# Casting layer 0's feed-forward 2 weights by GpSimd's DRAM-to-DRAM transfers, with the norm vector applied to the row tiles on VectorE

### What is the reference?

```python
D_MODEL, SEQ, DEPTH, D_FF = 1024, 4096, 2, 2816     # x: (8, 4096, 1024) float32
def swiglu(x, w_gu, w_down):                         # w_gu 1024 x 5632, w_down 2816 x 1024
    g, u = jnp.split(x @ w_gu, 2, axis=-1)
    return (jax.nn.silu(g) * u) @ w_down
def rms_norm(x, g):
    y = x * lax.rsqrt(jnp.mean(x * x, axis=-1, keepdims=True) + 1e-6)
    return y * g
for l in range(DEPTH):
    x = x + 0.5 * rms_norm(swiglu(rms_norm(x, ffn1_pre_g[l]), ffn1_w_gu[l], ffn1_w_down[l]), ffn1_post_g[l])
    proj = rms_norm(x, mix_pre_g[l]) @ w_in[l]       # RG-LRU, window attention, Conformer convolution
    ...
    x = x + rms_norm(y @ w_out[l], mix_post_g[l])
    x = x + 0.5 * rms_norm(swiglu(rms_norm(x, ffn2_pre_g[l]), ffn2_w_gu[l], ffn2_w_down[l]), ffn2_post_g[l])
```

### What does the change do?

The 34 slabs of feed-forward 2 of layer 0 are no longer staged, cast by ScalarE and stored. GpSimd issues 88 transfers (22 x 3 for gate/up, 22 for down), each from the float32 weight in DRAM to the bf16 scratch in DRAM, from unit 46 on at four fifths of a unit each, with at most six slabs outstanding; job 2 then loads its slabs from the scratch like every later job. As the slabs no longer carry the norm vector, VectorE multiplies it into the row tile in the same instruction that scales it, for feed-forward 2 of chunks 0 to 7; the vector lies, on all partitions, in the staging buffer ST[3], and background casts use ST[2] alone. The tables for MU and TAPS are written differently and hold the same values. The SBUF scratch for dynamic transfers stays at 512 bytes a partition.

```diff
--- before.py
+++ after.py
@@ -187,13 +188,10 @@
     _cv.append((u, 0, slab_key(r), "in", r))
 for e, nm in enumerate(MKEYS[:7]):
     _cv.append((24 + 5 * e, 1, (nm, 0, 0), "mx", e))
-N_EARLY = 8
 _b = 0
-for key in [(nm, 0, 0) for nm in MKEYS[7:]] + [("gu2", 0, s) for s in range(N_EARLY)]:
+for key in [(nm, 0, 0) for nm in MKEYS[7:]]:
     _cv.append((UN[2, 0] + 3 + (5 * _b) // 2, 2, key, "bg", _b))
     _b += 1
-for r in range(2 * NU + N_EARLY, 3 * NU):
-    _cv.append((slab_end(r - NRING) + 1, 0, slab_key(r), "in", r))
 _u = UN[4, 0] + 3
 for nm, cnt in (("gu1", 22), ("dn1", 12), ("mix", 11), ("gu2", 22), ("dn2", 12)):
     for s in range(cnt):
@@ -223,6 +221,16 @@
     HELD.append(_held.get(PIECES[i]))
     _held[PIECES[i]] = i
 
+GU_PARTS = ((0, 3), (3, 6), (6, 8))
+DIRECT = [("gu2", 0, _s) for _s in range(NJ)] + [("dn2", 0, _s) for _s in range(12)]
+DIRECT_PARTS = {key: 3 if key[0] == "gu2" else 1 if key[2] % 6 == 5 else 2 for key in DIRECT}
+DIRECT_SUM = {}
+for _e, _key in enumerate(DIRECT):
+    DIRECT_SUM[_key] = DIRECT_PARTS[_key] + (DIRECT_SUM[DIRECT[_e - 6]] if _e >= 6 else 0)
+DIRECT_AT = table()
+for _i, (_key, _h) in enumerate((key, h) for key in DIRECT for h in range(DIRECT_PARTS[key])):
+    DIRECT_AT[46 + (4 * _i) // 5].append((_key, _h))
+
 NEXT_OF = {}
 for i, (u, key, kind, dst) in enumerate(CV):
     if kind != "bg":
@@ -273,7 +280,7 @@
 
 
 def build():
-    assert NTAP == 62, NTAP
+    assert NTAP == 62 * NP, NTAP
     nc = bass.Bass("TRN2", target_bir_lowering=False, dynamic_dma_scratch_size=512)
     x_d = nc.dram_tensor("x", [SEQ, D], F32, kind="ExternalInput").ap()
     dr = {n: nc.dram_tensor(n, list(WSHAPES[n]), F32, kind="ExternalInput").ap() for n in WNAMES}
@@ -281,6 +288,8 @@
     xs_d = nc.dram_tensor("xs", [SEQ, D], F32, kind="Internal").ap()
     scr = {c[1]: nc.dram_tensor(f"scr_{c[1][0]}_{c[1][1]}_{c[1][2]}", [128, 2048], BF16, kind="Internal").ap()
            for c in CV}
+    for c in DIRECT:
+        scr[c] = nc.dram_tensor(f"scr_{c[0]}_{c[1]}_{c[2]}", [128, 2048], BF16, kind="Internal").ap()
 
     with ExitStack() as es:
         def sb(name, shape, dt):
@@ -386,10 +396,13 @@
                 return FW[dst % NRING][:]
             if kind == "mx":
                 return MW[dst % 3][:]
-            return ST[2 + dst % 2][:].bitcast(BF16)
+            return ST[2][:].bitcast(BF16)
 
         def cv_width(i):
-            nm, l, s = CV[i][1]
+            return key_width(CV[i][1])
+
+        def key_width(key):
+            nm, l, s = key
             return 1024 if nm in ("dn1", "dn2") and s % 6 == 5 else 2048
 
 
@@ -772,8 +787,8 @@
                     wait_slab_free(act, dst - NRING)
                 if kind == "mx" and dst >= 3:
                     wait_stored(act, CV_OF[MKEYS[dst - 3], 0, 0])
-                if kind == "bg" and i > 1 and CV[i - 2][2] == "bg":
-                    wait_stored(act, i - 2)
+                if kind == "bg" and CV[i - 1][2] == "bg":
+                    wait_stored(act, i - 1)
                 o = cv_dest(i)
                 for h in range(2):
                     sl, c = ST_COUNT[i, h]
@@ -1018,7 +1033,12 @@
                 elif i >= NPE + 2:
                     dve.wait_ge(s.tr[i % 2], 16 * ((i - NPE) // 2))
                 dve.wait_ge(s.prs, i + 1)
-                dve.tensor_scalar(XB[i % 2][:], xrow(p, t), sm(8 + i % 8), None, ALU.mult).then_inc(s.pxb, 1)
+                if stage == 3 and p < 8:
+                    dve.wait_ge(s.g2, 16)
+                    dve.scalar_tensor_tensor(XB[i % 2][:], xrow(p, t), sm(8 + i % 8), G2[:], ALU.mult,
+                                             ALU.mult).then_inc(s.pxb, 1)
+                else:
+                    dve.tensor_scalar(XB[i % 2][:], xrow(p, t), sm(8 + i % 8), None, ALU.mult).then_inc(s.pxb, 1)
 
             def row_copy(p, t):
                 i = PN[p, 1, t]
@@ -1331,6 +1351,23 @@
                     pool.wait_ge(s.osq, 8 * k + 2 * t + 2)
                     root(sm(48 + t), sm(40 + t), sm(44 + t), EPS).then_inc(s.ors, 1)
 
+            def cast_in_dram(key, h):
+                nm, l, x = key
+                e = DIRECT.index(key)
+                if h == 0 and e >= 6:
+                    pool.wait_ge(s.direct[e % 6], 16 * DIRECT_SUM[DIRECT[e - 6]])
+                if nm == "gu2":
+                    k0, k1 = GU_PARTS[h]
+                    c0 = (x % 2) * DFF + (x // 2) * 256
+                    src = dr["ffn2_w_gu"][l].rearrange("(k p) c -> p k c", p=128)[:, k0:k1, c0:c0 + 256]
+                    out = scr[key][:, k0 * 256:k1 * 256].rearrange("p (k c) -> p k c", c=256)
+                else:
+                    hh, q = divmod(x, 6)
+                    src = dr["ffn2_w_down"][l].rearrange("(j p) c -> p j c", p=128)[
+                        :, 4 * q + 2 * h:4 * q + 2 * h + 2, hh * 512:hh * 512 + 512]
+                    out = scr[key][:, h * 1024:(h + 1) * 1024].rearrange("p (j c) -> p j c", c=512)
+                pool.dma_start(out, src).then_inc(s.direct[e % 6], 16)
+
             pool.memset(NH[:], -0.5)
             pool.memset(X[2][:, 0, :], 0.0).then_inc(s.prp, 1)
             pool.memset(IDF, 0.0).then_inc(s.prp, 1)
@@ -1351,6 +1388,8 @@
                         root(sm(32 + (f % 2) * 4 + t), dn_ss(f, 0, t), dn_ss(f, 1, t), 16.0 * EPS).then_inc(s.frs, 1)
                 for k, sl in MIX_AT[n]:
                     mixer(k, sl)
+                for key, h in DIRECT_AT[n]:
+                    cast_in_dram(key, h)
                 for it in PSQ_AT[n]:
                     i = PN[it]
                     pool.wait_ge(s.psq, i + 1)
@@ -1469,8 +1508,11 @@
                     wait_slab_free(sp, r - NRING)
                 if key not in loaded:
                     loaded[key] = r
-                    wait_stored(sp, CV_OF[key])
-                n = cv_width(CV_OF[key])
+                    if key in DIRECT_PARTS:
+                        sp.wait_ge(s.direct[DIRECT.index(key) % 6], 16 * DIRECT_SUM[key])
+                    else:
+                        wait_stored(sp, CV_OF[key])
+                n = key_width(key)
                 sp.dma_start(FW[r % NRING][:, 0:n], scr[key][:, 0:n]).then_inc(s.fw[r % NRING], 16)
 
             def load_mw(k, i):
@@ -1522,6 +1564,7 @@
                 u = 30 if p == 2 else UN[LANE[1, 2], 6] if p == 3 else UN[LANE[p - 1, 1], 6]
                 for t in range(NT):
                     x_at.setdefault(u + 2 * t, []).append((p, t))
+            last_in = max(i for i, c in enumerate(CV) if c[2] != "bg")
             gf_at = {UN[JOBS[m][0], 2]: m for m in range(1, len(JOBS))}
 
             for t in range(NT):
@@ -1553,6 +1596,9 @@
                     sp.wait_ge(s.prv, 2)
                 for p, t in x_at.get(n, ()):
                     load_x(p, t)
+                if n == UN[2, 4]:
+                    sp.wait_ge(s.cast, last_in + 1)
+                    vec(G2, "ffn2_pre_g", 0, s.g2)
                 if n in gf_at:
                     m = gf_at[n]
                     sp.wait_ge(s.dml, DN[JOBS[m - 1][-1], 1, 3] + 1)
```

More of the change, by code:

```diff
@@ L113 @@
 LAST_SLOT = 62
+PLACE = {0: [3 + (s * 29) // 62 for s in range(63)], 1: [2 + (s * 30) // 62 for s in range(63)],
+         15: [5 + (s * 27) // 62 for s in range(63)]}
+BASE = {0: UN[2, 0], 1: UN[3, 0], 15: UN[LANE[14, 2], 0]}
 def MU(k, s):
[L117 to L122, removed]
+    if k in PLACE:
+        return BASE[k] + PLACE[k][s]
     return UN[LANE[k - 1, 2], 0] + 5 + s
@@ L258 @@
         FWL_AT[slab_end(r - NRING) + 1].append(r)
+TAPN = {k: {s: 4 if s in (3, 4) else 2 if s in (5, 9) else 3 for s in range(3, 24)} for k in range(NP)}
 TAPS = {}
[L261 to L267, removed]
+for _k in range(NP):
+    _i = 0
+    for _s, _n in sorted(TAPN[_k].items()):
+        TAPS[_k, _s] = [divmod(i, 2)[::-1] for i in range(_i, min(62, _i + _n))]
+        _i += _n
 NTAP = sum(len(v) for v in TAPS.values())
@@ L333, in build @@
         PROW = X[2][0:NROW, 1, 0:256].rearrange("p (l c) -> p l c", l=2)
+        G2 = ST[3]
         XNS = XNT[2][:].rearrange("p a b -> p (a b)").bitcast(F32).rearrange("p (a b) -> p a b", a=2)
@@ L438, in build @@
         s.ybt, s.gf, s.gmx = sem("ybt"), sem("gf_ld"), sem("gm_ld")
+        s.direct = [sem(f"direct{i}") for i in range(6)]
+        s.g2 = sem("g2_ld")
         s.pg, s.par, s.wg = sem("pg_ld"), sem("par_ld"), sem("wg_ld")
@@ L1037, in taps @@
                 l = k // 8
-                for cc, i in TAPS[sl]:
+                for cc, i in TAPS[k, sl]:
                     n = 62 * k + 2 * i + cc
@@ L1151, in mixer @@
                     dve.tensor_tensor(GATE, GATE, TI, ALU.mult).then_inc(s.yy, 1)
-                if sl in TAPS:
+                if (k, sl) in TAPS:
                     taps(k, sl)
```

### Where does the old version spend its time?

The page is one execution under the profiler, slowest core; times in us unless marked ns, Lnnn a source line. Parts: engine busy times, 40 slices in busy tenths (PEclk is TensorE's granted clock), DMA queues, the critical chain, the costliest instruction groups (busy, mean ns, idle before and its releaser), DMA issues.

```text
span 4797.5 us, 75538 instructions; the slowest of 8 cores (4771.2 to 4797.5 us)
## 1 busy us (share of the span) xinstructions
PE 4509.4 (94%) x21968; PEld 2058.0 (43%) x22408; DVE 3053.0 (64%) x5089; ACT 2025.2 (42%) x4273; POOL 502.2 (10%) x989
## 2 busy tenths in 40 slices
PE   7987868999999999999999999999999999999889
PEld 3433323444444444444444444444444444444434
DVE  3257654757667476675757667585766758576763
ACT  5645564544444454544433333333333333333341
POOL 0010101110011110011010011111001110100110
PEclk8998989999999999999999999999999999999999
DMA  8976767877978878898865556556556665655534
GB/s 257 283 213 206 212 207 231 252 233 235 265 225 262 237 228 259 246 274 233 253 197 166 177 179 192 172 178 171 166 174 183 193 167 180 170 164 165 160 105 155
DMA packets 586144, 986.86 MB, mean 206 GB/s; under 512 B 259752, under 2 KB 368528, under 8 KB 585744
## 3 DMA queue, kind: packets, MB, share of 16 engines
q1 hardware_dynamic: 585744, 982.01, 68.9%
HBM read 810.94 MB, written 114.29 MB: 193 GB/s over the span
## 4 chain that ended last, share of the span: by engine, by line
PE 69%; DVE 9%; issue 8%; DMA 6%; ACT 5%; SPq 2%; POOL 1%; DVEq 0%; ACTq 0%; POOLq 0%
PE ps L497 20%; PE ps L509 19%; PE ps L540 8%; PE ps L567 7%; PE ps L706 4%; PE ps L552 4%; PE ps L527 3%; DVE mf L1047 2%; DMA st<-ffn_w_down 2%; DMA xnt<-xb 2%; DMA st<-w_in 1%; DVE t L987 1%; DMA st<-ffn_w_gu 1%; DVE x L1010 1%; ACT st L800 1%
## 5 line engine op out<-in xcount | busy, mean ns | idle before, releaser
L497 PE MATMUL ps<-xnt,fw 128*128 128x512 bf16 x5472 | 1344.4, 386 | 128.4 <-DVE t L987 92.1
L509 PE MATMUL ps<-xnt,fw 128*128 128x512 bf16 x5524 | 1331.3, 381 | 5.8 <-issue 0.2
L497 PEld LDWEIGHTS ps<-xnt,fw 128*128 128x128 bf16 x5632 | 542.8, 99 | 786.2 <-issue 188.5
L987 DVE SCALAR_TENSOR_TENSOR t<-t,ps 128x512 f32<-128x512 f32 x704 | 481.2, 684 | 618.8 <-ACT t L760 618.2
L760 ACT ACTIVATE t<-ps 128x512 f32<-128x512 f32 x704 | 416.6, 595 | 1030.9 <-PE ps L497 991.0
L509 PEld LDWEIGHTS ps<-xnt,fw 128*128 128x128 bf16 x5632 | 554.4, 98 | 676.4 <-issue 21.1
L540 PE MATMUL ps<-fw,ht 128*128 128x512 bf16 x2918 | 657.7, 382 | 6.5 <-DVE t L987 3.2
L1047 DVE SCALAR_TENSOR_TENSOR mf<-cin,par,mf 128x512 f32<-128x512 bf16 x960 | 661.4, 744 | 0.0
L993 DVE TENSOR_TENSOR ht<-t,ps 128x512 bf16<-128x512 f32 x682 | 468.8, 687 | 151.0 <-PE ps L509 106.8
L540 PEld LDWEIGHTS ps<-fw,ht 128*128 128x128 bf16 x2976 | 291.9, 98 | 365.9 <-issue 29.0
L1285 POOL TENSOR_SCALAR sm<-sm 128x1 f32<-128x1 f32 x256 | 72.7, 284 | 3097.1 <-ACT xnt L830 1770.9
(11 more groups left out here) (161 smaller groups left out, 3780.7 us busy)
## 6 DMA issues: line engine op xcount, KB each, us to landing
fw<-scr_gu SPq DMA_DIRECT2D x646, 512.0 KB, 5.5
fw<-scr_dn SPq DMA_DIRECT2D x290, 512.0 KB, 4.3
st<-ffn_w_gu SPq DMA_DIRECT2D x160, 512.0 KB, 8.2
st<-ffn_w_down SPq DMA_DIRECT2D x76, 512.0 KB, 8.1
scr_gu<-st SPq DMA_DIRECT2D x52, 512.0 KB, 6.3
mw<-scr_w SPq DMA_DIRECT2D x48, 512.0 KB, 3.9
scr_gu<-fw SPq DMA_DIRECT2D x36, 512.0 KB, 7.3
x<-x SPq DMA_DIRECT2D x32, 512.0 KB, 10.0
```

Source lines behind the costliest of these rows:

```text
L497: ins = pe.matmul(bank(bg), w[:, kc * 256 + (j % 2) * 128:kc * 256 + (j % 2) * 128 + 128], xnt[:, kc, :], start=kc == 0, stop=kc == 7)
L509: ins = pe.matmul(bank(bg + 1), w[:, kc * 256 + (j % 2) * 128:kc * 256 + (j % 2) * 128 + 128], xnt[:, kc, :], start=kc == 0, stop=kc == 7)
L987: dve.scalar_tensor_tensor(tt, tt, 1.0, bank(fbank(f) + 2 * (j % 2)), ALU.add, ALU.mult).then_inc(s.q, 1)
```

### How long did it take before?

| | before |
|---|---|
| three timed runs | 5119.11, 4794.38, 5088.82 us (median 5088.82) |
| the profiled execution's own time | 4799.06 us |
| its span (slowest core) | 4797.5 us |
| spans of the eight cores | 4771.2 to 4797.5 us |
| busy PE, DVE, ACT, GpSimd | 94%, 64%, 42%, 10% of the span |
| mean granted TensorE clock | 0.981 |

### Did it help?

New time over old: 1.0107, so slower.

The changed kernel is slower: the ratio of its time to that of the kernel before is 1.0107, with a 95% interval of 1.0085 to 1.013, so about 51 us on 4795 us. It was forecast to be 24 us faster.

A forecast was written before the change was run, and what follows sets the result against it. TensorE was taken to bound the kernel as a whole, but not where the change acts; gains of 52 us less costs of 28 us made 24 us less than 4794, or 4770 us, with a range of 4725 to 4850 us.

The forecast's parts named there:

- Job 2 falls by 44 us to the length of job 1: Job 2, casting layer 0's feed-forward 2 weights: without stagings, casts and stores, 252 us falls to about 208, giving 44 us.
- Job 1 gains 8 us by losing eight background casts: Job 1: relieved of eight background casts of 4 us, mostly off the chain, it gives perhaps 8 us more.
- The transfers in the first 200 us cost 12 us, the other 64 cost 12 us through late roots: About 24 transfers on engines 98% busy cost 12 us; 64 among GpSimd's inverse roots delay roots at job turns, 12 us.
- GpSimd can hold only one transfer at a time: GpSimd's small scratch: at 7.8 us each the last 64 need 500 us, not about 270; half the excess gives about 4880 us.
- VectorE pays 4 us for the norm vector: VectorE's row scaling: 0.75 us grows to an estimated 1.2 us with the second tensor, 32 times, mostly hidden: 4 us.

### Why was the prediction wrong?

The main cause: the 88 casting transfers from DRAM to DRAM cost 84 us where they stand, where 24 us had been put for them, and all else that the change does gives back only 33. The changed kernel took 1.0107 of the time before, and the same kernel without these transfers 0.9931. Their cost has two sides. They hold GpSimd, one transfer at a time, 417 us in the first 800, with the inverse roots and the memsets that open a mixer queued behind; and they take time of the transfer engines from the turned rows and weight slabs.

In the changed kernel the trace shows the hold at the costliest place. At the end of job 0 TensorE stood idle for 26 to 28 us in one piece, waiting through VectorE for a root that stood behind six held transfers, while turned rows landed after 4.6 us, close to the 4.0 us without transfers. But taking the hold away doesn't take the cost away. With a scratch six times as deep the hold fell from 417 to 37 us, yet only 21 of the 84 us returned (about 15 us either way): the transfers then came in bursts, turned rows landed after 13.4 us, and at the end of job 0 TensorE waited 18 us for VectorE, which had waited 10 us for a turned row. The 63 us that were left need not be traffic alone, as the 88 issues still take GpSimd about 0.73 us each, 64 us in all. Two further runs had one side at a time, each larger than in the change: float32 copies issued by ScalarE, with GpSimd free, lost 94 us, and small transfers that GpSimd waited for, with next to no bytes, 156 us. Each side alone is thus enough to turn the gain into a loss, the two do not add, and how the 84 us of the changed kernel divide between them is not shown.

Point by point:

- *Job 2 falls by 44 us to the length of job 1.* Right in mechanism and in size, as the kernel without the transfers shows: from the last attention rows of mixer 0 (late in job 1) to those of mixer 1 (late in job 2) it needs 211 to 213 us instead of 253 to 260, and its whole time is 33 us less. In the changed kernel the same stretch took 226 to 232 us, as GpSimd's transfers still ran in it. That TensorE is busy for only 12 of 25 us there was the reading of one poor stretch: from 530 to 760 us it was busy for 166 of 230 us.
- *Job 1 gains 8 us by losing eight background casts.* Wrong: without the transfers the stretch of job 1 from mixer 0's first matmul to its last attention rows took 159 to 162 us, against 153 to 158 before. The prediction left out that the norm vector takes one of the two staging buffers of the background casts. With one buffer ScalarE waited 8 to 10 us for a store in job 1, and TensorE 10 to 12 us for ScalarE, where it had waited 2. Whether the eight casts gave something that this ate is not shown.
- *The transfers in the first 200 us cost 12 us, the other 64 cost 12 us through late roots.* These are the terms that failed: together they are 84 us. Job 0 ended 42 to 48 us late (mixer 0 began at 352 to 359 instead of 303 to 315 us), and by the end of mixer 0 the loss was about 60 us. The prediction saw both mechanisms and priced each as a delay of single instructions. It left out that GpSimd's stream is not paced by the jobs: it stops at the first root that is not ready. So only 12 transfers, not 24, had been issued by 144 us (the next root came at 262 us), and the next twelve, 3.6 to 10.8 us apart, stood among and just ahead of the roots that end job 0.
- *GpSimd can hold only one transfer at a time* was the named way to the slow side, with 7.8 us each and 4880 us. The mechanism was there; the median transfer landed after 4.4 to 5.1 us (core 5), so the price was less. The Trainium skill says of such transfers ("DMA: Bandwidth & Descriptors", section "SWDGE vs HWDGE vs iDMA") that GpSimd writes their descriptors into rings in SBUF. If it is the ring that fills, a deeper one should free GpSimd, and the trace agrees: 417 us of hold became 37 us. The Trainium skill ("SBUF — State Buffer", section "A bandwidth-pool intuition that's wrong (but worth ruling out)") names another cause of such a stall, VectorE's lock on the port that the two share. The traces speak against it here: VectorE was idle for 32.7 us while six transfers were held, and its work was the same with the deep scratch, where the hold was nearly gone.
- *VectorE pays 4 us for the norm vector.* The tile took 1.28 us where 1.2 was estimated, and leaving the vector out gave no measurable gain (1.0122 [1.0062, 1.0182] against 1.0107): small, as forecast.
- The Trainium skill ("DMA: Bandwidth & Descriptors", section "Issuing engines are not separate DMA queues") says that transfers of all issuers run on the same 16 engines and interleave. The copies issued from ScalarE agree: beside them SyncE's weight loads took 11.2 us instead of 4.3 (core 4, 270 to 420 us).

The time of about 4845 us lies inside the range given, but the kernel became slower where a gain was forecast. That it lies inside owes nothing to the sum: the gain was put at 52 us and was 33 (with the norm vector and the missing buffer in it), and the transfers were put at 24 us and cost 84.

What stays open: whether the casts would be cheap in a place with room on the transfer engines. Every placement tried began in job 0, and a later start wasn't tried. A scratch between 512 and 3072 bytes was not tried either, which might free GpSimd without the bursts.

### What carries over to other kernels?

Before a transfer is put into the program of an engine that others wait for, list what stands behind it there and price it as held until the transfer ahead of it has drained; then look how deep its descriptor scratch is. An average transfer load of 0.6 to 0.7 over a stretch says little about room: what counts is what lands in the few microseconds where a chain waits for a turned row or a slab. And take the ceiling first, with the new work left out: here it was 33 us, less than the 84 us that the transfers cost in the stretch where they were put. Last, a buffer that the change borrows belongs in the sum: here one staging buffer less made TensorE wait 10 us longer in one place.

### What did the runs show of the hardware?

- With 512 bytes a partition of dynamic scratch, GpSimd could not issue a DRAM-to-DRAM cast of 128 x 768 elements before the previous one had drained (mostly 2.4 to 12.5 us of idle ahead of each); with 3072 bytes it issued six in a row in 4.3 us.
- Casting 34 slabs DRAM to DRAM took 2.9% of 16 engines' span of 4882.6 us, 142 us of packet time for 17.31 MB written, that is 122 GB/s written.
- A casting transfer of 16 x 64 elements (2 KB written), waited for by its issuer, landed after 2.4 us in the median and 7.7 us at most beside the other traffic.
- A turned row of 128 x 1024 bf16 landed after 4.0 us beside the normal loads and after 13.4 us beside casts in bursts that took 30.5% of the transfer engines.
- After 27.7 us without a matmul TensorE stood at a granted clock of 0.50, and eight matmuls took 3.57 us instead of 1.89.
